# Hybrid short-conv and GLA step on eight cores: raw rows transposed, scales moved to evictions, 0.5 MB transfers

## The diff under test

Four things are done together.

1. Rows are transposed as they come from memory. norm_g is put on at the eviction of the transposes (there it is one number per partition). The row scale 1/root is put on later, at the evictions of the projections (a number per row, so per partition again), twice where u is a product of two projections; for the code, where rows lie along the free axis, it is spread over 32 partitions by a matmul of ones with diagonal matrices. The load of norm_g over 128 partitions (g_rows) is gone. The squares are computed after piece 5.
2. Own rows come in four transfers by columns ahead of everything; the 448 other rows in four transfers by columns behind unit 0 and unit 1. They are transposed in 16 steps of one column block each, some between the matmuls of key pieces.
3. The order of the units is q, k, k, q, q, q, k, q, q, q, q, and then the rest, with k at group units 2, 9, 24, 39, 50. Key blocks 0 and 1 are interleaved: their first halves stand in one unit, their second halves in the next.
4. Each piece is a transfer of its own (0.5 MB, 4 KB rows with a stride of 8 KB) into one of eight half slots, refilled when its own piece is done.

```diff
-K_AFTER = (3, 7, 14, 22, 30, 38, 44, 50)
+K_AFTER = (2, 9, 24, 39, 50)
-UNITS = [("q", n) for n in range(HK)]
+UNITS = [("q", 0), ("k", 0), ("k", 1), ("q", 1), ("q", 2), ("q", 3), ("k", 2)] + [("q", n) for n in range(4, HK)]
...
+def key_piece(i):
+    return (i % 2, i // 2) if i < 4 else (i // 2, i % 2)
...
         @block.sync
-            sp.dma_start(h_rows[:, 0, :], x_rows_d[0]).then_inc(x_in[0], 16)
-            sp.dma_start(ext_rows[:, :], x_ext_d).then_inc(x_in[4], 16)
-            sp.dma_start(g_rows[:, :], norm_g_d[0].partition_broadcast(P)).then_inc(g_in, 16)
+            for q in range(4):
+                c = slice(CH * q * P, CH * (q + 1) * P)
+                sp.dma_start(own_rows[0:OWN, c], x_rows_d[0, 0:OWN, c]).then_inc(own_in[q], 16)
+                sp.dma_start(own_rows[OWN:NX, c], x_ext_d[:, c]).then_inc(own_in[q], 16)
             for u, (kind, n) in enumerate(UNITS):
-                if 1 <= u <= 3:
-                    sp.dma_start(h_rows[:, u, :], x_rows_d[u]).then_inc(x_in[u], 16)
-                if u >= SLOTS:
-                    sp.wait_ge(piece_done, 2 * (u - SLOTS) + 2)
...
-                if u < NUNIT - 1:
-                    sp.dma_start(raw[u % SLOTS][:, :, :], src).then_inc(raw_in[u % SLOTS], 16)
...
+                if 1 <= u <= 2:
+                    for q in (2 * u - 2, 2 * u - 1):
+                        c = slice(CH * q * P, CH * (q + 1) * P)
+                        sp.dma_start(h_rows[:, :, c], x_rows_d[:, :, c].rearrange("t p c -> p t c")).then_inc(oth_in[q], 16)
+                for a in range(2):
+                    s = 2 * u + a
+                    if s >= 2 * SLOTS:
+                        sp.wait_ge(piece_done, s - 2 * SLOTS + 1)
...
+                    sp.dma_start(raw[u % SLOTS][:, a, :], src).then_inc(raw_in[s % (2 * SLOTS)], 16)
...
         TensorE
-            def turn_x(t):
...
-                    pe.wait_ge(x_scaled, i + 1)
+            def turn_own(q):
+                pe.wait_ge(own_in[q], 32)
+                for k in range(CH):
+                    c = (CH * q + k) * P
+                    tr = nc.tensor.transpose(bank[:, 2 + q, k * NX:(k + 1) * NX], own_rows[:, c:c + P], ident[0:NX, 0:NX])
+                tr.then_inc(own_turned, 1)
+            def turn_others(k):
+                if k % CH == 0:
+                    pe.wait_ge(oth_in[k // CH], 16)
...
+                for t in range(4):
+                    tr = nc.tensor.transpose(bank[:, TURN_BANKS[k], t * P:(t + 1) * P], h_rows[:, t, k * P:(k + 1) * P], ident)
+                tr.then_inc(oth_turned, 1)
...
+                MM(bank[0:2 * RANK, 2, 0:NR], ones_32[:, :], diag[:, 4, 0:NR], start=True, stop=True)
...
         ScalarE
+            def oth_highs(k):
+                act.wait_ge(oth_turned, k + 1)
+                A(oth_hi[:, k, :], bank[:, TURN_BANKS[k], OWN:TP], ACT.Copy, scale=vecs[:, V_NG + k:V_NG + k + 1]
+                  ).then_inc(oth_hi_set, 1)
...
-                return A(dst, pair_of(name, NR), ACT.Sigmoid)
+                return A(dst, pair_of(name, NR), ACT.Sigmoid, scale=stat[0:NR, T_ROW:T_ROW + 1])
...
         VectorE
-                    V.scalar_tensor_tensor(out=src[0:n, c], in0=src[0:n, c], scalar=one, in1=g_rows[0:n, c],
-                                           op0=ALU.mult, op1=ALU.mult).then_inc(x_scaled, 4 // parts)
...
+            def oth_lows(k):
+                dve.wait_ge(oth_hi_set, k + 1)
+                V.scalar_tensor_tensor(out=oth_lo[:, k, :], in0=bank[:, TURN_BANKS[k], OWN:TP],
+                                       scalar=vecs[:, V_NG + k:V_NG + k + 1], in1=oth_hi[:, k, :].bitcast(F32),
+                                       op0=ALU.mult, op1=ALU.subtract).then_inc(oth_lo_set, 1)
...
-                V.tensor_tensor(row, pair_of(name, NR), row, ALU.mult).then_inc(freed(name)[0], 1)
+                V.scalar_tensor_tensor(out=row, in0=pair_of(name, NR), scalar=stat[0:NR, scale:scale + 1], in1=row,
+                                       op0=ALU.mult, op1=ALU.mult).then_inc(freed(name)[0], 1)
```

More of the change, by code:

```diff
@@ L7 @@
 ACT = mybir.ActivationFunctionType
+AX = mybir.AxisListType
 F32 = mybir.dt.float32
@@ L61 @@
 GROUP_UNITS += [(name, half * HK // 2 + n) for half in range(2) for name in GROUPS[-2:] for n in range(HK // 2)]
-K_AFTER = (3, 7, 14, 22, 30, 38, 44, 50)
+K_AFTER = (2, 9, 24, 39, 50)
 AH_AFTER = tuple(HK * G["gg0"] + 4 + (HK - 1) * n for n in range(NAH // 2))
-UNITS = [("q", n) for n in range(HK)]
+UNITS = [("q", 0), ("k", 0), ("k", 1), ("q", 1), ("q", 2), ("q", 3), ("k", 2)] + [("q", n) for n in range(4, HK)]
 for at_unit, group_unit in enumerate(GROUP_UNITS):
-    UNITS += [("k", j) for j in range(NJ) if K_AFTER[j] == at_unit]
+    UNITS += [("k", j) for j in range(3, NJ) if K_AFTER[j - 3] == at_unit]
     UNITS += [("ah", n) for n in range(NAH // 2) if AH_AFTER[n] == at_unit]
@@ L74 @@
 END = {name: max(n for n, piece in enumerate(PIECES) if piece[0] == name) for name in ("q", "k", "ah") + GROUPS}
+def key_piece(i):
+    return (i % 2, i // 2) if i < 4 else (i // 2, i % 2)
+KEYS_OF = {piece: key_piece(piece[1]) for piece in PIECES if piece[0] == "k"}
+K_LAST = [max(POS[piece] for piece in KEYS_OF if KEYS_OF[piece][0] == j) for j in range(NJ)]
+CH = KT // 4
 C_ID, C_KEEP, C_PRIOR = 0, P, P + OTH
@@ L185, in hybrid_kernel @@
         assert zb_at + 2 * DV * 4 + 4 * NR * 4 <= r4 + NJ * TP * 4
-        ext_rows, g_rows = put("ext_rows", [LS + HALO, D], F32, r4), put("g_rows", [P, D], F32, r4 + D * 4)
+        own_rows = put("own_rows", [NX, D], F32, r4)
         r5 = take(NJ * NR * 4)
         own_a, q_dec = put("own_a", [P, NJ, NR], F32, r5), put("q_dec", [P, NJ, NR], F32, r5)
+        diag, ones_32 = put("diag", [P, 5, P], F32, r5), put("ones_32", [P, 2 * RANK], F32, r5 + 5 * P * 4)
         own_b, own_k, own_q = (put(n, [P, NJ, NR]) for n in ("own_b", "own_k", "own_q"))
@@ new lines, in _ @@
+                for a in range(2):
+                    s = 2 * u + a
+                    if s >= 2 * SLOTS:
+                        sp.wait_ge(piece_done, s - 2 * SLOTS + 1)
+                    if kind == "k":
+                        j, half = KEYS_OF["k", 2 * n + a]
+                        src = w_q_k_d[HK + j][:, half * W:(half + 1) * W]
+                    else:
+                        whole = w_q_k_d[n] if kind == "q" else x_ah_d[n] if kind == "ah" else w_all_d[GROUP_UNITS.index((kind, n))]
+                        src = whole[:, a * W:(a + 1) * W]
+                    sp.dma_start(raw[u % SLOTS][:, a, :], src).then_inc(raw_in[s % (2 * SLOTS)], 16)
@@ L410, in _ @@
             MM = nc.tensor.matmul
-            def turn_x(t):
[L414 to L418, removed]
-                    pe.wait_ge(x_scaled, i + 1)
[L420 to L433, removed]
-                else:
[L435 to L457, removed]
+            def code():
+                pe.wait_ge(lr_wlo, 1)
+                pe.wait_ge(own_lo, 4)
+                pe.wait_ge(oth_lo_set, KT)
+                for hi, lo, b, c in ((x_hi, x_lo, 2, slice(0, NR)), (oth_hi, oth_lo, 3, slice(0, OTH))):
+                    for k in range(KT):
+                        both = bank[0:2 * RANK, b, c], lr_split[:, k, :, :].rearrange("p a r -> p (a r)"), hi[:, k, c]
+                        one = bank[0:RANK, b, c], lr_split[:, k, 0, :], lo[:, k, c]
+                        for out, lhs, rhs in ((both, one) if k == 0 else (one, both)):
+                            mm = MM(out, lhs, rhs, start=(k == 0 and lhs is both[1]), stop=(k == KT - 1 and lhs is both[1]))
+                mm.then_inc(lr_done, 1)
@@ new lines, in _, with spread_rows @@
+            pe.wait_ge(ident_in, 16)
+            for q in range(4):
+                turn_own(q)
+            def spread_rows():
+                pe.wait_ge(diag_set, 1)
+                pe.wait_ge(lr_saved, 1)
+                MM(bank[0:2 * RANK, 2, 0:NR], ones_32[:, :], diag[:, 4, 0:NR], start=True, stop=True)
+                for t in range(4):
+                    c = slice(max(t * P, OWN), (t + 1) * P)
+                    mm = MM(bank[0:2 * RANK, 3, c.start - OWN:c.stop - OWN], ones_32[:, :], diag[:, t, c.start - t * P:P],
+                            start=True, stop=True)
+                mm.then_inc(spread, 1)
@@ L458, in logits_of @@
+            def logits_of(j):
+                if j == 0:
+                    pe.wait_ge(k_saved, 2)
+                    pe.wait_ge(lr_scaled, 1)
+                    pe.wait_ge(w2_in, 32)
+                else:
+                    pe.wait_ge(abs_done, j)
+                MM(bank[:, 4, 0:NR], w2[:, j * P:(j + 1) * P], lr_t[:, 0:NR], start=True, stop=True)
+                MM(bank[:, 5, 0:OTH], w2[:, j * P:(j + 1) * P], lr_t[:, NR:NT], start=True, stop=True
                    ).then_inc(logits, 1)
@@ L470, in q_piece @@
                 for a, (wp, xp) in enumerate(PARTS):
+                    if a == 1 and k % CH == 0:
+                        pe.wait_ge(own_lo, k // CH + 1)
                     if a == 2:
```

(155 more changed lines are left out.)

231 lines of the change are left out of this document (100 added, 131 removed).

## The program it belongs to

```
h = x * rsqrt(mean(x^2) + eps) * norm_g
proj = h @ w_in            # gates ga, gb; cB, cC, cx, cg; q, k, v, gg; rank-16 code lr
u = cC * cx                # causal depthwise conv of width 3 over u
za = cB * conv * silu(cg)
log_a = log_sigmoid(lr @ w_alpha2 + b_alpha) / 16
o = gated linear attention(q * DK**-0.5, k, v, log_a, state)
zb = rmsnorm(o) * gla_norm_g * silu(gg)
x = x + (sigmoid(ga) * (za @ w_branch_a) + sigmoid(gb) * (zb @ w_branch_b)) @ w_out
y = rmsnorm(x) * final_norm_g
```

## Where the time went without the edit

| | |
|---|---|
| time, median of 3 runs | 824.22 us (823.68 to 824.94) |
| profiled execution, span of the slowest core | 818.0 us |
| spans of the eight cores in it | 788.8 to 818.0 us |
| TensorE matmul busy | 740.7 us, 91% |
| VectorE, ScalarE busy | 598.6 us, 501.5 us |
| moved by DMA | 218.54 MB, mean 267 GB/s |
| 1 MB weight transfers, issue to landing | 7.8 us (w_all), 8.6 us (w_q_k), medians |

### One profiled run, no edit

One profiled execution on the slowest core, in us unless ns is written; L12 is line 12 of the kernel. 1 busy time (PEld: TensorE's weight loads), 2 busy tenths in 40 slices (PEclk: granted clock), 3 DMA queues, 4 the chain that ended last, 5 costly groups with the idle time before them and its releaser, 6 DMA issues.

```text
span 818.0 us, 9540 instructions; the slowest of 8 cores (788.8 to 818.0 us)
## 1 busy us (share of the span) xinstructions
PE 740.7 (91%) x3688; PEld 489.1 (60%) x3688; DVE 598.6 (73%) x687; ACT 501.5 (61%) x613; POOL 21.0 (3%) x36
## 2 busy tenths in 40 slices
PE   1699999799999999999989999998998999789884
PEld 1475785758576687765656656576575555445542
DVE  3896485977767756779887876876766777687876
ACT  4755956556545554596677866666556666366564
POOL 1100100000000000000000000000000010100000
PEclk9899999999999999999999999999999999999998
DMA  9945468596969768789989997977979898989992
GB/s 275 317 162 205 155 207 285 181 295 217 316 214 294 227 218 276 251 261 308 321 288 312 330 328 251 313 252 240 320 239 335 294 312 268 286 316 318 293 331 74
DMA packets 31305, 218.54 MB, mean 267 GB/s; under 512 B 3757, under 2 KB 3757, under 8 KB 5506
## 3 DMA queue, kind: packets, MB, share of 16 engines
q1 hardware_dynamic: 29192, 211.15, 78.7%
q0 software_dynamic: 1840, 6.19, 2.5%
q10 hardware_dynamic: 228, 0.59, 0.2%
HBM read 214.94 MB, written 2.98 MB: 266 GB/s over the span
## 4 chain that ended last, share of the span: by engine, by line
PE 50%; DMA 29%; DVE 11%; ACT 7%; issue 2%; SPq 0%; DVEq 0%; ACTq 0%
PE bank L568 30%; DMA raw<-w_all 21%; PE bank L513 9%; DVE low L1123 5%; ACT high L771 4%; DMA raw<-w_q_k 4%; PE bank L592 4%; DMA raw<-x_ah 2%; PE bank L474 2%; DMA g_rows<-norm_g 1%; DVE decay L1167 1%; DVE h_rows L1088 1%; PE bank L441 1%; PE bank L457 1%; PE bank L666 1%
## 5 line engine op out<-in xcount | busy, mean ns | idle before, releaser
L1123 DVE TENSOR_TENSOR low<-raw,high 128x1024 fp32r<-128x1024 f32 x392 | 464.6, 1222 | 192.8 <-ACT high L771 190.8
L771 ACT ACTIVATE high<-raw 128x1024 fp32r<-128x1024 f32 x392 | 394.2, 1054 | 219.9 <-DMA raw<-w_all 195.6
L568 PE MATMUL bank<-low,x_hi 128*72 128x512 f32 (+1 forms) x448 | 143.6, 402 | 9.0 <-DVE low L1123 6.4
L568 PE MATMUL bank<-high,x_hi 128*72 128x512 f32 (+1 forms) x448 | 143.7, 402 | 7.0 <-ACT high L771 6.9
L568 PE MATMUL bank<-high,x_lo 128*72 128x512 f32 (+1 forms) x448 | 140.8, 396 | 0.0
L568 PEld LDWEIGHTS bank<-low,x_hi 128*72 128x72 f32 (+1 forms) x448 | 60.3, 143 | 61.9 <-DVE low L1123 30.9
L568 PEld LDWEIGHTS bank<-high,x_hi 128*72 128x72 f32 (+1 forms) x448 | 60.8, 144 | 50.9 <-ACT high L771 15.7
L568 PEld LDWEIGHTS bank<-high,x_lo 128*72 128x72 f32 (+1 forms) x448 | 64.1, 143 | 40.7 <-issue 1.3
L513 PE MATMUL bank<-all_hi,high 128*128 128x260 f32 x256 | 52.2, 285 | 1.2 <-ACT high L771 1.2
L513 PE MATMUL bank<-all_lo,high 128*128 128x260 f32 x256 | 51.5, 283 | 0.0
L513 PEld LDWEIGHTS bank<-all_hi,high 128*128 128x128 f32 x256 | 39.5, 188 | 3.9 <-ACT high L771 3.5
(11 more groups left out here) (231 smaller groups left out, 769.2 us busy)
## 6 DMA issues: line engine op xcount, KB each, us to landing
raw<-w_all SPq DMA_DIRECT2D x175, 1024.0 KB, 7.8
raw<-w_q_k SPq DMA_DIRECT2D x16, 1024.0 KB, 8.6
h_rows<-x_rows SPq DMA_DIRECT2D x4, 1024.0 KB, 19.5
raw<-x_ah SPq DMA_DIRECT2D x4, 1024.0 KB, 9.2
state<-s POOLq DMA_DIRECT2D x4, 512.0 KB, 10.3
state_s<-state POOLq DMA_DIRECT2D x4, 512.0 KB, 8.2
g_rows<-norm_g SPq DMA_DIRECT2D x1, 1024.0 KB, 11.8
raw<-w_all SPq DMA_DIRECT2D x2, 512.0 KB, 6.7
```

The costliest lines, as they stand in the source:

```text
L568: mm = MM(bank[0:rows, 2 * PAIR[name] + n, :], lhs, (hi, lo)[wp][:, n * HW:(n + 1) * HW], start=(k == 0 and a == 0), stop=(k == KT - 1 and ...
L771: A(high[s % HIS][:, :], raw[s // 2 % SLOTS][:, s % 2, :], ACT.Copy).then_inc(hi_ready, 1)
L1123: V.tensor_tensor(low[s // 2 % SLOTS][:, s % 2, :], raw[s // 2 % SLOTS][:, s % 2, :], high[s % HIS][:, :].bitcast(F32), ALU.subtract).then ...
```

## Forecast, written ahead of the run

The prediction took TensorE to bound the kernel over most of its length, but not at the start. It summed 824 - 9 (start) - 1 (clock) - 3 (half slots) = 811 us, range 799 to 823.

## On the chip

The edit saved 1.0% of the run time.

The kernel after takes 817.08 us (median; 809.89 to 828.62, 16 runs), the kernel before in the same runs 824.47 us. In some runs the cores of one die have a lower clock and take longer; the ratios here, and the times called undisturbed, are of the other runs. The ratio is 0.9895, 95% interval 0.9854 to 0.9936, so about 8.7 us less (0.0105 x 824.5) where 13 us less were forecast. The profiled execution took 812.4 us by the clock of the runs, 810.6 us from first to last instruction.

What follows compares the result with a forecast made beforehand.

Steps and rivals of the forecast that it cites:

- 1 us for an earlier clock: At the start: full clock reached earlier, about 1 us gained; clocks of 0.83 and 0.91 lost about 4 us.
- a term of 10 us: At the start: the forecast gain of 10 us, 9 from less idle time and about 1 from an earlier full clock.
- 13 to 15 us of idle time at the start in place of 23.4, a gain of 9: At the start: g_rows load and row scaling leave the path, first q matmuls some 11 us in, 9 us less TensorE idle.
- They cover the fetching of the 4 MB of other rows: At the start: key pieces, each 5.8 us of TensorE for 0.5 MB, hide 13 us of fetching at 313 GB/s.
- Since the stream behind the start is limited by TensorE: Behind the start: TensorE, busy 192.6 of 200 us between 300 and 500 us, limits, so the start's gain is kept.
- Half slots ... I give this 3 us: Weight stream: pieces start when their own half lands, refill comes one piece sooner; 3 us, DMA holding 29% of the chain.
- Transfers of 4 KB rows run at a lower rate: Strongest rival, in DMA's 237 us of the chain: 6% costs 14 us, giving 828 us; chance of slower 0.13 overall.
- Key pieces moved forward leave the later stream short: Weaker rival, later stream: too little TensorE work to hide transfers, part of the gain given back; no size or own chance.

Runs made afterwards that it cites:

- the first four experiments: Against the kernel before: half slots alone 0.987, small transfers with whole refill 840.47 us. Against the kernel after: whole slots 1.001, key block 2 later 0.993 (ratios to kernel before).
- the last two: The kernel after unchanged, ratio 0.987; the kernel after with whole slots and key block 2 later, ratio 1.000; both ratios to the kernel before.

## Looking back

### Why the prediction was right about the time and wrong about the cause

The prediction said 811 us, 13 us less, with a range of 799 to 823; measured were 817.08 us, 8.7 us less by the ratio. It built the sum from 9 us for an earlier start, 1 us for an earlier clock and 3 us for half slots. The runs turn this round: half slots alone gave a ratio of 0.987 (0.980 to 0.994), about 11 us less; everything else alone, with whole 1 MB slots, 1.001 (0.997 to 1.005); and both together 0.9895 (0.9854 to 0.9936). The main cause of the gain is the refill by half slots. That the time came out in the range is luck: a term of 10 us that brought nothing and one of 3 us that brought 11.

**"13 to 15 us of idle time at the start in place of 23.4, a gain of 9."** This is the step that failed. The first q matmul does start at 14 us instead of 24, near the 11 us forecast. But with the new start and whole slots the waits of TensorE in the first 130 us sum to 21.8 us, against 24.6 before. The wait for scaled rows (20.2 us) was replaced by waits for transfers: 6.9 us for the own rows, 4.8 us for the weights of the first q piece and 5.0 us for those of the first key piece. Another 2.3 us at 110 us are ScalarE's, which is busy there with the exponentials of the decays. Short gaps count as well. Take for each matmul the median distance to the next start for its shape as its cost, and call the rest unused: in the first 130 us that is 32.5 us before and 33.3 us with the new start and whole slots (means of eight cores; time lost to a lower clock is in it). So at 130 us nothing is left of the 9 us, nor of the 1 us for the clock. With half slots too it is 28.8 us, but the 4 us are gone when the last key piece ends its work: that comes at 319.4 us with half slots alone and at 323.4 with the whole change (324.7 before).

**"They cover the fetching of the 4 MB of other rows."** This overlap was wrong at its first link: the key pieces' own weights have to come at the same time. The first unit of them was issued at 6.8 us, between the transfers of the rows, and took 20 us to land, so TensorE stood still for 4.5 to 5.9 us until 28 us.

**"Since the stream behind the start is limited by TensorE."** It took 192.6 busy us of 200 at its word. But matmuls overlap, so lengths can't be added: 30 in a row take 6.96 us in the chain, 0.232 us each, while each is listed with some 400 ns. The Trainium skill, in "Perfetto Trace Analysis", section "Tensor Engine Instruction (MATMUL, LD_WEIGHTS)", says that the profiler estimates the end of a matmul and doesn't observe it; the chain here agrees that lengths can't be added up. By distances between starts TensorE has work for about 182 of the 200 us in the kernel before: 670 matmuls of 128x512 at 0.232 us are 155 us, 96 of two key pieces took 11.8 us in the chain, and 216 small ones at 0.06 to 0.11 us are some 15 us. That is 91%, as much as DMA's share of 0.91. An ordinary piece costs TensorE 1.39 us, and its 0.5 MB take 1.75 us at the 300 GB/s of that stretch; a key piece costs 5.8 us. So the limit changes from piece to piece, and the slots have to carry one over the other. The stream was not limited by TensorE alone: half slots alone shortened it by about 10 us between 200 us and the end (mean of eight cores).

**"Half slots ... I give this 3 us."** The right mechanism with the wrong size: it brought 11 us. The account of the weight queue shows where. Its share times the span is the time for which DMA engines were busy with it; the rest is time in which they were not. Means of the eight cores of one execution each:

| kernel | span, us | share | busy, us | rest, us |
|---|---|---|---|---|
| before | 802.3 | 78.6% | 630 | 172 |
| before with half slots | 791.8 | 84.8% | 671 | 120 |
| before, two small transfers per unit, whole refill | 833.1 | 80.0% | 666 | 167 |
| after with whole slots | 804.2 | 79.7% | 641 | 164 |
| the same with one key block later | 802.9 | 79.9% | 642 | 161 |
| after | 804.4 | 83.9% | 675 | 130 |
| after, again | 796.3 | 84.2% | 670 | 126 |
| after with one key block later | 792.5 | 85.4% | 677 | 116 |

(The executions are from separate measurements, on more than one chip, so differences of some us between rows mean little; in the third row two cores had a lower clock.) Half slots take 52 us off the rest, from 172 to 120: a transfer is issued one piece sooner, and a piece starts when its own half is there, so more of the 4 MB is on its way at any time. In the kernel before, SyncE waited for TensorE ahead of nearly every refill, 531 us over 171 of the 175 transfers of w_all: the slots, not the issuing, held the stream. With half slots it still waits, 457 us over 344.

**"Transfers of 4 KB rows run at a lower rate."** The rival named a true cost, and its rate was right (6% foreseen): the same 211.2 MB kept the DMA engines busy 671 us instead of 630, 6 to 7% more. But it acts on all of the DMA engines' work, 41 us, not on DMA's share of the chain alone (14 us), and it had to be set against the 52 us above, not against 3. With the small transfers but without the earlier refill the kernel took 840.5 us where the kernel before took 808.6 to 820.4, so the cost alone is 20 to 32 us, and the earlier refill and start win 40. The Trainium skill, in "DMA: Bandwidth & Descriptors", section "Measured (HBM→SBUF, 128 partitions, SWDGE, issued from GpSimd)", advises transfers of at least 1 MiB, from measurements on a single core. The trace agrees that smaller ones cost more DMA time (666 us instead of 630 with nothing else changed). By that advice alone the change would have lost. Whether the row length or the number of transfers makes the difference was not separated.

**"Key pieces moved forward leave the later stream short."** That the keys in front waste DMA time was the natural story, and the windows seemed to tell it: 119 GB/s from 40 to 100 us with the new start and whole slots, against 172 in the kernel before. Moving one key block back raised it to 153 GB/s and changed nothing that can be measured (ratio 1.000, 0.994 to 1.006, against 1.001). The other key blocks were left in front, so their place is not tested. What takes back the 4 us that the new start still had at 130 us with half slots is open.

**The lower clock** of the profile after was no part of the prediction, and the result does not need it: the same kernel in a later measurement had 0.98 to 0.99 on all cores and a ratio of 0.987.

### What to carry to other kernels

In a stream through few slots ask first how long a slot lies idle between the last use and the next landing; splitting the slots in two cut the idle DMA time from 172 to 120 us here, and that outweighed 41 us of extra DMA time for smaller transfers. Don't read 96% busy on TensorE as a limit before counting its work by the distances between starts: it was 91% here, no more than DMA had. When a start is made earlier, sum all waits up to a point well behind it: an engine that is freed of one wait meets the next one, here mostly for weights that share the first 30 us with everything else. And when a wait is put down to an engine, look at what that engine was waiting for.

### What the runs showed of the hardware

- The same 211.2 MB of weights took 622 to 644 us of the DMA engines' time in transfers of 1 MB with 8 KB rows, and 663 to 677 us in transfers of 0.5 MB with 4 KB rows (eight cores each).
- The granted clock can sit at 0.81 in some stretches, beside 0.5 and 1.0. It did on all cores of the first profiled execution of the kernel after (means of 0.89 to 0.97), on two cores of that of the kernel with small transfers and whole refill (0.93 to 0.94), and on none of the other six profiled. At 0.81 matmuls of 128x512 had medians of 432 to 433 ns and started 263 ns apart, against 392 to 394 ns and 231 ns at 1.0.
- The kernel before had a median of 824.47 us in its first 16 runs, while its undisturbed runs took 808.6 to 820.4 us beside the first four experiments, on one chip, and 806.7 to 818.4 us beside the last two, on another. So times of separate measurements are compared here only as ratios.
